# Top-256 search in prompt attention: seven of 32 counts by signs on ScalarE, weighings on GpSimd, and maxima, index products and relus moved ahead in their slots

## What was changed

In 7 of the 32 steps of a search ScalarE counts: it sums the signs of candidate minus score, and VectorE judges that sum. VectorE keeps 25 counts, spread unevenly over the 16 slots. The next candidate is formed by a scalar operation with `miss` as its per-row scalar, in place of one with two tensor inputs. The weight of an index head is applied by GpSimd, not by ScalarE. VectorE's logits with maximum come ahead of a slot's counts, TensorE's index products ahead of a slot's last weighings, and ScalarE's relus ahead of the slot's exponential. `choose` has 15 steps in place of 8, and the scores are scaled up by 2 to the 48th.

```diff
...
+def judge_signs(v, step, width, signs, miss):
+    return v.tensor_scalar(miss, signs, float(width - 2 * TOPK), float(1 << (BITS - 1 - step)), ALU.is_gt, ALU.mult)
+def flip(v, step, miss, cand):
+    if step == 0:
+        return v.tensor_scalar(cand, miss, 1 << (BITS - 2), None, ALU.bitwise_xor)
+    if step == BITS - 1:
+        return v.tensor_scalar(cand, cand, miss, None, ALU.bitwise_xor)
+    return v.tensor_scalar(cand, cand, miss, 1 << (BITS - 2 - step), ALU.bitwise_xor, ALU.bitwise_xor)
...
-CHOOSE_STEPS = 8
-def choose(v, x, ties, cand, cnt, low):
-    least = cand.bitcast(F32)
-    yield v.tensor_scalar(ties, x, least, 0.0, ALU.is_gt, ALU.add, accum_out=cnt)
-    yield v.tensor_scalar(cnt, cnt, -1.0, float(TOPK), ALU.mult, ALU.add)
-    yield v.tensor_scalar(ties, x, least, None, ALU.is_equal)
+CHOOSE_STEPS = 15
+LIFT = float(2.0 ** 48)
+NORMAL = float(2.0 ** -126)
+LEAST_LIFTED = float(2.0 ** -86)
+UP = float(1.25 * 2.0 ** -24)
+def choose(v, x, ties, cand, cnt, own, low):
+    found, above, equal, step_up, left = (own[:, k:k + 1] for k in range(5))
+    pattern, size = cand.bitcast(F32), step_up
+    yield v.tensor_scalar(size.bitcast(I32), cand, 0x7fffffff, None, ALU.bitwise_and)
+    yield v.tensor_scalar(above, size, NORMAL, None, ALU.is_ge)
+    yield v.tensor_scalar(found, pattern, above, None, ALU.mult)
+    yield v.tensor_scalar(ties, x, found, 0.0, ALU.is_gt, ALU.add, accum_out=cnt)
+    yield v.tensor_scalar(step_up, size, LEAST_LIFTED, UP, ALU.max, ALU.mult)
+    yield v.tensor_scalar(above, cnt, float(TOPK), step_up, ALU.is_ge, ALU.mult)
+    yield v.tensor_scalar(found, found, above, None, ALU.add)
+    yield v.tensor_scalar(ties, x, found, 0.0, ALU.is_equal, ALU.add, accum_out=equal)
+    yield v.tensor_scalar(above, cnt, float(TOPK), equal, ALU.is_ge, ALU.mult)
+    yield v.tensor_scalar(left, cnt, -1.0, float(TOPK), ALU.mult, ALU.add)
+    yield v.tensor_scalar(left, left, above, None, ALU.add)
     yield v.tensor_tensor_scan(ties, ties, ties, 0.0, ALU.add, ALU.max)
-    yield v.tensor_scalar(ties, ties, cnt, None, ALU.is_gt)
-    yield v.scalar_tensor_tensor(out=ties, in0=x, scalar=least, in1=ties, op0=ALU.is_le, op1=ALU.mult)
-    yield v.scalar_tensor_tensor(out=x, in0=x, scalar=least, in1=ties, op0=ALU.is_lt, op1=ALU.max)
+    yield v.tensor_scalar(ties, ties, left, step_up, ALU.is_gt, ALU.mult)
+    yield v.scalar_tensor_tensor(out=x, in0=ties, scalar=found, in1=x, op0=ALU.add, op1=ALU.is_gt)
     yield v.tensor_scalar(x, x, low, None, ALU.mult)
...
         count = sb("count", [P, 1])
+        signs = sb("signs", [P, TOTAL], I8)
+        lean = sb("lean", [P, 1])
+        found = sb("found", [P, 5])
         relu = sb("relu", [P, 2, SPAN + 16])
...
-        def searched(t):
-            return (3 * BITS + 1 + CHOOSE_STEPS) * max(0, t + 1 - FIRST_TOPK) + (t >= FIRST_TOPK)
+        SEARCH = [(1, 1), (2, 0)] * 4 + [(2, 0), (2, 1)] * 3 + [(1, 0), (0, 0)]
+        SIGNED = []
+        for by_v, by_act in SEARCH:
+            SIGNED += [False] * by_v + [True] * by_act
+        assert len(SIGNED) == BITS and not SIGNED[-1]
+        def steps_beside(t, g, h):
+            u, j = (t, 8 + 4 * g + h) if g < 2 else (t + 1, 4 * (g - 2) + h)
+            if not FIRST_TOPK <= u < QT:
+                return None
+            first = sum(v + a for v, a in SEARCH[:j])
+            by_v, by_act = SEARCH[j]
+            return u, range(first, first + by_v), first + by_v if by_act else None
+        def candidate_set(t, step):
+            per = 1 + 3 * BITS - sum(SIGNED) + CHOOSE_STEPS
+            return per * (t - FIRST_TOPK) + (t > FIRST_TOPK) + 1 + 3 * step - sum(SIGNED[:step])
+        def signs_counted(t, step):
+            return sum(SIGNED) * (t - FIRST_TOPK) + sum(SIGNED[:step + 1])
...
                     wait(pool, mask_here[1], 16)
+                if 0 in heads:
+                    wait(pool, wi_here, 16 * u)
                 for h in heads:
...
                         k += 1
+                        wait(pool, relu_done, k)
+                        of = relu[:, (k - 1) % 2, 0:w]
+                        pool.tensor_scalar(of, of, wi[u % 2][:, h:h + 1], 1.0, ALU.mult, ALU.mult).then_inc(weighted, 1)
                         wait(pool, weighted, k)
...
-            def weigh(blocks, W, n, values):
+            def weigh(blocks, W, n, values, between=None):
                 nb = W // P
+                if between and not len(blocks):
+                    between()
                 grp, bank = state["group"] % 2, state["group"] % 2
...
                         ready = state["turned"]
+                    if between and two[-1] == blocks[-1] and not over:
+                        between()
                     for done, copied, at in ready:
+                        if between and over and done == two[0]:
+                            between()
                         wait(pe, tr_copied, copied)
...
                             split_products("ttr", q_a[:, 4 * (g - 2) + h, :], ka_high, ka_low, W, n)
+                        of = index_at(t, 4 * g + h)
+                        index = (lambda: indexer(*of)) if of else None
                         if g > 0:
-                            weigh(share(t + 1, h, 4), W, n, values(g - 1))
+                            weigh(share(t + 1, h, 4), W, n, values(g - 1), index)
                         elif t > 0:
-                            weigh(share(t, h, 4), width(t - 1), n, values(3))
-                        if index_at(t, 4 * g + h):
-                            indexer(*index_at(t, 4 * g + h))
+                            weigh(share(t, h, 4), width(t - 1), n, values(3), index)
+                        elif of:
+                            index()
...
             def softmax(W, n, h):
-                k = len(spans(W))
-                n["ttr"].add(k)
-                n["full"].add(k)
+                n["ttr"].add(len(spans(W)))
                 wait(act, ttr_done, n["ttr"].at())
...
                     wait(act, acc_done, n["acc"].at(-1))
-                    act.activation(relu[:, b, 0:w], S[s][:, 0:w], ACT.Relu, scale=HD ** -0.5 * HEADS ** -0.5).then_inc(relu_done, 1)
+                    act.activation(relu[:, b, 0:w], S[s][:, 0:w], ACT.Relu, scale=HD ** -0.5 * HEADS ** -0.5 * LIFT).then_inc(relu_done, 1)
                     n["relu"].add()
-                    wait(act, relu_done, n["relu"].at())
-                    act.activation(relu[:, b, 0:w], relu[:, b, 0:w], ACT.Copy, scale=wi[t % 2][:, h:h + 1]).then_inc(weighted, 1)
                     n["acc"].add()
-            def indexer(u, h):
-                if h == 0:
-                    wait(act, wi_here, 16 * u)
-                relus(u, h, width(u), n)
+            def count_signs(t, step):
+                W = width(t)
+                wait(act, topk_step, candidate_set(t, step))
+                wait(act, signs_done, signs_counted(t, step) - 1)
+                act.activation(signs[:, 0:W], scores[t % 3][:, 0:W], ACT.Sign, bias=cand[:].bitcast(F32), scale=-1.0,
+                               accum_out=lean[:]).then_inc(signs_done, 1)
...
                             copies(share(t, h, 4), t, n)
+                        n["full"].add(units(t))
+                        if index_at(t, 4 * g + h):
+                            u, head = index_at(t, 4 * g + h)
+                            relus(u, head, width(u), n)
                         softmax(width(t), n, h)
-                        if index_at(t, 4 * g + h):
-                            indexer(*index_at(t, 4 * g + h))
+                        beside = steps_beside(t, g, h)
+                        if beside and beside[2] is not None:
+                            count_signs(beside[0], beside[2])
...
-            def search(t, steps):
+            def search(t, steps, by_scalar):
...
                         chained(n, v.memset(cand[:], 0))
+                    elif SIGNED[step - 1]:
+                        judge_scalar(t, step - 1)
                     chained(n, count_at_least(v, ties[:, 0:W], scores[t % 3][:, 0:W], cand[:], count[:]))
                     chained(n, judge(v, step, count[:], miss[:]))
-                    chained(n, next_candidate(v, step, miss[:], cand[:]))
-            def steps_beside(t, g, h):
-                half = BITS // 2
-                if g >= 2:
-                    first = (4 * (g - 2) + h) * half // 8
-                    return t + 1, range(first, first + half // 8) if has_next_scores(t) else ()
-                first = half + (4 * g + h) * half // 8
-                return t, range(first, first + half // 8) if t >= FIRST_TOPK else ()
+                    chained(n, flip(v, step, miss[:], cand[:]))
+            def judge_scalar(t, step):
+                wait(v, signs_done, signs_counted(t, step))
+                chained(n, judge_signs(v, step, width(t), lean[:], miss[:]))
+                chained(n, flip(v, step, miss[:], cand[:]))
...
                         bias = scores[t % 3]
```

(13 more changed lines are left out.)

## The program it belongs to

```
scores(q, s) = sum over 8 heads h of w[q,h]/sqrt(8) * relu(q_idx[q,h] . k_idx[s] / 8)
A: keep the 256 highest admissible keys s <= q of each query (ties: the earlier key first),
   p = softmax over them of qa[q,r] . ka[s] / 8, for 8 heads r;  out = p @ va
B: p = softmax over s <= q of qb[q,r] . kb[s] / 8 + (c_q - c_s), for 8 heads r;  out = p @ vb
   (c is the running sum of the log forget values)
```

## Baseline

| what | before |
|---|---|
| median of three runs | 4552.09 us (4550.96 to 4556.97) |
| the profiled execution | 4553.73 us, span 4552.0 us, mean granted clock 0.919 |
| TensorE matmul, busy | 3872.5 us (85%) |
| TensorE weight load, busy | 3173.1 us (70%) |
| VectorE, busy | 2642.4 us (58%) |
| ScalarE, busy | 1805.9 us (40%) |
| GpSimd, busy | 901.0 us (20%) |

### One profiled run, no edit

The page is one execution under the profiler, slowest core; times in us unless marked ns, Lnnn a source line. Parts: engine busy times, 40 slices in busy tenths (PEclk is TensorE's granted clock), DMA queues, the critical chain, the costliest instruction groups (busy, mean ns, idle before and its releaser), DMA issues. The chain is left out here.

```text
span 4552.0 us, 59541 instructions
## 1 busy us (share of the span) xinstructions
PE 3872.5 (85%) x22300; PEld 3173.1 (70%) x22300; DVE 2642.4 (58%) x4813; ACT 1805.9 (40%) x2619; POOL 901.0 (20%) x847
## 2 busy tenths in 40 slices
PE   6999467778878888788788757979999999999997
PEld 5888344455555555545536545869999999999997
DVE  4333079999899999888425444633353353443533
ACT  3333245565555666554442212123233232332331
POOL 0222333332222332220076720000000000000000
PEclk9999668889898999889889877989999999999998
DMA  4333211000000000000086723344544445345442
GB/s 142 110 122 125 91 58 34 28 19 17 17 17 17 17 15 8 13 13 5 22 287 191 216 70 128 129 134 112 141 120 129 116 134 142 111 120 136 126 125 66
DMA packets 452070, 412.43 MB, mean 91 GB/s; under 512 B 25840, under 2 KB 404411, under 8 KB 451852
## 3 DMA queue, kind: packets, MB, share of 16 engines
q1 hardware_dynamic: 403460, 256.99, 19.8%
q0 software_dynamic: 48400, 152.64, 10.2%
HBM read 339.73 MB, written 69.69 MB: 90 GB/s over the span
## 5 line engine op out<-in xcount | busy, mean ns | idle before, releaser
L506 DVE TENSOR_SCALAR_CACHE_REDUCE at_ties<-at_scores,at_cand 128x272 f32<-128x272 f32 (+14 forms) x480 | 685.3, 1428 | 9.1
L1549 PE MATMUL ff_ps<-ff_h_high,ff_w_high 128*128 128x412 f32 x1760 | 620.2, 352 | 25.0 <-DVE ff_w_low L1643 25.0
L1550 PE MATMUL ff_ps<-ff_h_low,ff_w_high 128*128 128x412 f32 x1760 | 616.1, 350 | 0.0
L1551 PE MATMUL ff_ps<-ff_h_high,ff_w_low 128*128 128x412 f32 x1760 | 613.3, 348 | 0.0
L1643 DVE TENSOR_TENSOR ff_w_low<-ff_w_raw,ff_w_high 128x2048 fp32r<-128x2048 f32 (+1 forms) x150 | 375.7, 2505 | 188.8 <-ACT ff_w_high L1598 188.6
L1598 ACT ACTIVATE ff_w_high<-ff_w_raw 128x2048 fp32r<-128x2048 f32 (+1 forms) x150 | 311.4, 2076 | 360.1 <-PE ff_ps L1551 357.9
L1023 ACT ACTIVATE at_pT_sb<-tr 128x512 f32<-128x512 f32 x544 | 304.4, 594 | 343.3 <-PE tr L899 342.5
L1010 ACT ACTIVATE at_probs<-at_probs,at_nmax 128x144 f32<-128x144 f32 (+15 forms) x256 | 310.3, 1212 | 328.3 <-DVE at_nmax L1090 327.6
L819 POOL TENSOR_TENSOR at_scores<-at_relu,at_scores 128x688 f32<-128x688 f32 (+18 forms) x175 | 293.5, 1677 | 725.1 <-ACT at_relu L1049 713.5
L879 PE MATMUL S<-at_kbT,at_queries_b 73*128 73x512 f32 (+16 forms) x768 | 308.6, 532 | 109.3 <-DMA at_kbT<-dram_KTD 38.4
L1549 PEld LDWEIGHTS ff_ps<-ff_h_high,ff_w_high 128*128 128x128 f32 x1760 | 331.4, 188 | 27.6 <-issue 25.7
(11 more groups left out here) (370 smaller groups left out, 7379.1 us busy)
## 6 DMA issues: line engine op xcount, KB each, us to landing
ff_w_raw<-in_w_gate SPq DMA_DIRECT2D x110, 512.0 KB, 4.0
ff_w_raw<-in_w_up SPq DMA_DIRECT2D x110, 512.0 KB, 5.3
ff_w_raw<-in_w_down SPq DMA_DIRECT2D x80, 704.0 KB, 6.4
out_PN<-pn POOLq DMA_DIRECT2D x17, 1000.0 KB, 6.0
at_q_raw<-dram_QTA SPq DMA_DIRECT2D x124, 128.0 KB, 2.9
x_in<-in_x_rows SPq DMA_DIRECT2D x17, 512.0 KB, 3.6
dram_HN<-x_in POOLq DMA_DIRECT2D x17, 512.0 KB, 7.7
dram_QTA<-qaiT POOLq DMA_DIRECT2D x17, 512.0 KB, 5.2
```

What stands on the lines that cost most here:

```text
L506: return v.tensor_scalar(out, x, cand.bitcast(F32), 0.0, ALU.is_ge, ALU.add, accum_out=cnt)
L1549: pe.matmul(out, w_high[p][:, w], high, start=first, stop=False)
L1550: pe.matmul(out, w_high[p][:, w], low, start=False, stop=False)
L1551: return pe.matmul(out, w_low[p][:, w], high, start=False, stop=last)
```

## On the chip

New time over old: 0.9597, so faster.

| | before | after |
|---|---|---|
| median | 4554.53 us (4550.96 to 4558.37, 4 runs) | 4367.95 us (4366.25 to 4381.51, 4 runs) |
| span of the profiled execution | 4552.0 us | 4365.9 us |
| VectorE, busy | 2642.4 us | 2430.9 us |
| ScalarE, busy | 1805.9 us | 1763.1 us |
| GpSimd, busy | 901.0 us | 1066.9 us |

The ratio is 0.9597, 95% interval 0.9575 to 0.9618: 187 us less. VectorE lost 2642.4 - 2430.9 = 211.5 us of work, 1.13 us for each us of time.

A forecast was written before the change was run, and what follows sets the result against it. VectorE was taken to bound prompt attention. Signed counts (159 us), next candidate (35 us) and an even choice of keys gave some 195 us; two thirds, 130 us, were counted, predicting 4420 us, between 4340 and 4490.

The forecast's parts named there:

- VectorE as the bound: In prompt attention, about 580 to 2170 us, the chip waits mostly on VectorE, busy 1485 of 1800 us; TensorE next.
- ScalarE as even: ScalarE gives 176 us of weighings to GpSimd and takes 105 sign counts costing about 150 us: even.
- VectorE's cut: In prompt attention VectorE loses some 195 us of work, not all of which reaches the end.
- The signed counts: 7 of 32 counts leave VectorE: 105 counts are 150 us, about 159 us with their accumulator reads.
- The next candidate: Forming it takes 314 ns on average, 141 us in all; the new form saves up to 70 us, counted as 35 us.
- the choice of the keys: On VectorE it trades two wide operations for some nine short ones and comes out about even.
- I take two thirds: Of VectorE's 195 us saved, only two thirds, 130 us, reach the kernel's time.
- the tie of VectorE to ScalarE: A signed count ties the two engines in both directions; one of two reasons for counting 130 of 195 us.
- that TensorE's work stays: TensorE's 1370 us in prompt attention stay; the other reason for counting 130 of 195 us.
- should pay for the handshakes: Products ahead of the weighings and maxima ahead of the counts offset the handshakes; no size given.
- The way to the other side: ScalarE waits about 2 us at each of 105 signed counts, delaying copies TensorE needs: about 4600 us; slower at chance 0.05.
- halved this saving: The next candidate's saving of up to 70 us is counted half, 35 us, as GpSimd may hold up the new form.

## Review

### Why the direction was right and the gain too small

**The main cause.** The kernel is shorter because VectorE has less to do in the search. The change took 211.5 us of work from VectorE (2642.4 to 2430.9 us) and added some 24 us of waits (for logits 95.8 to 116.1 us, for signs 0 to 3.5 us); the difference, 188 us, is the 187 us measured. In the stretch of the search VectorE is the engine that waits least for others: before the change some 101 us of 1584 us, where TensorE waited 327 us. That this is the cause is shown by putting parts back. With all 32 counts on VectorE again the kernel took 4460.5 us, 92.5 us more. With VectorE's maxima put back behind its counts, and nothing else changed, it took 4804.9 us: slower than before by 5.6%, with VectorE's work as small as after the change (2437.4 us). So the seven counts on ScalarE pay only because the maxima of the next slot lie between the order for a count and the judgement of it.

**What held.** The forecast was 4420 us (4340 to 4490), faster; it was 4367.95 us. It took VectorE as the bound, and cuts of VectorE's work did reach the time (92.5 us of 145.5 us, and 60 us with a cut of 62 us). It took ScalarE as even: the signs cost 133.1 us and 19.6 us for their accumulators, against 176 us of weighings given away. GpSimd weighs at 854 ns, ScalarE did at 880 ns. It put VectorE's cut at 195 us, and 211.5 us was measured; that these are so near is partly luck, as two terms missed in opposite directions. The signed counts gave 145.5 us (so much came back when they were taken out), where the forecast had 159 us. The next candidate and the choice of the keys gave 62 us, where it had 35 us and nothing. By their lines the next candidate gave 50 us and the choice some 11 us: the choice went from seven wide operations to six, and not by two fewer as the forecast read it.

**The step that was too small: "I take two thirds".** The share was laid on the whole of VectorE's cut. It came out right for the signed counts alone: they brought 92.5 us of 145.5 us, 64%. Of the two reasons given, the tie of VectorE to ScalarE cost VectorE only 3.5 us of waits for signs; the other, that TensorE's work stays, fits better, as what took the rest is VectorE's longer wait for TensorE's logits (61.8 us without the signed counts, 116.1 us with them). TensorE then waits longer for ScalarE's copies, which stand behind the sign counts (15.1 us without them, 60.1 us with them); that this is what makes the logits late is likely, but not shown. No run separates it from the simpler reading that VectorE, with less to do, comes to TensorE's logits sooner. The cut by the next candidate and the choice needs no other engine and came through nearly whole: without signed counts and without the moves the kernel took 4492.0 us, 60 us less than before, with 62 us less of VectorE's work. The weighings on GpSimd are in that run too; in the finished kernel they are worth 26 us, and what they are worth without the signed counts wasn't measured apart.

**The step without a number: the moves "should pay for the handshakes".** The moves are VectorE's maxima ahead of its counts, TensorE's index products ahead of its last weighings and ScalarE's relus ahead of its exponential. They got nothing in the sum. Without signed counts they brought 31.5 us (4492.0 to 4460.5 us). So, taken in this order, the parts are 60 us (next candidate, choice and weighings), 31.5 us (moves) and 92.5 us (signed counts). Two thirds of the forecast's own terms would be 23 us, nothing and 106 us; the forecast fell short by the first two. In another order the parts come out otherwise: signed counts without the moves cost 363 us (4492.0 to 4854.6 us), as VectorE then waited 396 us for the signs, 3.8 us for each of 105.

**The way to the other side.** The forecast's was that ScalarE waits for its candidates at about 2 us each and so delays the copies, at 4600 us. ScalarE does wait, 90 us in all, 0.9 us each on average and 2.5 us at most, and TensorE waits longer for the copies. The greater danger was the mirror of it: VectorE judges a signed count first thing in a slot, ScalarE makes that count behind the exponential, and the exponential needs the maximum that VectorE, in the order of before, had put last in the slot before. Three steps then run one behind the other. In one such slot of the kernel with all moves undone the maxima ended at 1924.2 us, the exponential took 1.69 us, the signs 1.79 us, and VectorE stood idle 3.64 us.

**Why the next candidate sped up.** In the kernel before, this operation on 128x1 took 158 ns at least, 159 ns in the median and 2739 ns at most. Of its 450 executions 73 took over 200 ns, and each of the 73 began while a GpSimd instruction was running and ended within 0.03 us of that instruction's end. One of them, with the GpSimd instruction that it met (1503.28 + 2.35 = 1505.63 us, 1504.16 + 1.48 = 1505.64 us):

```profile
1503.28 2.35 POOL L803 TENSOR_TENSOR at_q_a<-at_q_raw,at_q_a 64x1024 fp32r<-64x1024 f32 x1
...
1504.16 1.48 DVE L524 SCALAR_TENSOR_TENSOR at_cand<-at_miss,at_cand 128x1 int32<-128x1 int32 x1
```

The new form with `miss` as a scalar took 212 to 216 ns in all 450 places, with GpSimd busier; 134 of them ran wholly inside a GpSimd instruction. Before, and after (shortest, median and longest in ns):

```profile
L524 DVE SCALAR_TENSOR_TENSOR at_cand<-at_miss,at_cand x450: 158/159/2739, 580.4 to 2160.5; 128x1 int32<-128x1 int32 x150
...
L528 DVE TENSOR_SCALAR at_cand<-at_cand,at_miss x450: 212/214/216, 582.1 to 1976.9; 128x1 int32<-128x1 int32 x150
```

The forecast halved this saving for fear of the new form being held up too; it isn't. It is slower than the old one unhindered (214 against 159 ns), so 45 us came of the 70 us at best.

The Trainium skill ("GPSIMD Engine Reference", section 1, Specifications) states that GpSimd shares SBUF interfaces with VectorE and contends with "DVE instructions in a 2-port perf mode or with two SBUF inputs". The trace agrees: the old form has two tensors in SBUF as inputs and ranged to 2739 ns, and the new one, with one tensor and a scalar for each row, never went beyond 216 ns.

### What to carry to other kernels

Write down the account of the bounding engine, busy time plus waits, for every variant. The sum proves nothing by itself, but it shows at once which term a change moved: here a run that lost 437 us had nearly the same work on VectorE and 366 us more of waits for signs. When a step of a serial chain goes to another engine, look at what the giver does between ordering the work and needing the answer; if the other engine's list holds something that waits for the giver, put that first, or the offload turns into a row of single steps (here 4368 against 4805 us for the place of one call). Price a cut that stays on one engine nearly whole (here 60 of 62 us, with the weighings' move in it), and a cut by an offload lower where the receiver also feeds the next engine (here 64% came through).

### What the runs showed of the hardware that was not expected

A VectorE operation of 159 ns on a single column, with two tensors as inputs, can last until a GpSimd instruction that it meets has ended: 314 ns on average over 450, 2739 ns at most. With one tensor and a scalar for each row it never did so (216 ns at most).

ScalarE's signs run at the speed of exponentials: 1910 ns against 1907 ns at 1936 columns, the output as int8. No table is loaded for them: beside 256 exponentials and 105 signs one load of 1283 ns is left at the exponentials' line, as before the change. The Trainium skill ("ScalarE: Activation LUTs", section Rules for kernel authors) says to group functions by table set and to budget about 2.7 us for a switch of sets. That the signs need no load here fits one common set. The load's own row is 1.283 us in this trace; what a whole switch of sets takes isn't shown here.

Where TensorE waited more, its granted clock was lower and its work took longer. In the stretch of the search the mean granted clock was 0.92 after the change, where it waited 116 us for maxima, and 0.79 with all moves undone, where it waited 364 us for them; there nearly the same matmuls (7210 records against 7245) were busy 1417 us instead of 1192 us:

```profile
580.00:2464.00 1884.00, 1416.72 (x7210) 923.58 (x7208) 1222.03 (x2841) 861.44 (x1483) 604.34 (x448) 0.79 0.05 15
```

The clock lies between its two levels (1.2 and 2.4 GHz) as a mean over the stretch.
